# Query pairs of an attention trunk: rotated query in a buffer of its own, roundings on ScalarE, latent factor in two parts, samples interleaved, odd fox periods turn first

## The edit

There are four parts.

**The pairs.** The rotated query gets a buffer `turned[n]`: for pair 0 in the place of a square that is done with, for pairs 1 to 3 in that of `sq_sum`. `turn_cos` writes there and no longer waits for the swap; `take_raw(n)` now waits for the swap and the cosine of the pair before, instead of that pair's residual and small store. `turn_add` ends at the sum; the residual is `rope_rest`, which stands behind the next pair's `take_raw`. The last sum and residual move behind the stage (`last_rope` ahead of the key residuals, `last_rope_rest` behind them, `round_last_rope` on ScalarE behind the key roundings).

**The factor and the key.** `factors` is split into `residuals` (two operations, now in pair 1) and `factors` (two, in pair 2); the scaled latent follows there. GpSimd turns the key ahead of pair 0's sine, and VectorE's sum of the key goes ahead of raw(1). SP stores the latent later and some loads for the samples in another order.

**Roundings on ScalarE.** `round_pair`, `round_keys`, `round_gate` (with the gate's eight scalings) replace GpSimd's `split` for six weight blocks; GpSimd keeps the residual (`rest`).

```diff
+        turned = [r.take("mla_turned0", [P, T], F32, MLA_TOP + 4 * T)] + [at(104832, "turned", [P, T])] * (PAIRS - 1)
...
+            def round_pair(n):
+                j = BLOCKS - 2 + n
+                act.wait_ge(w_loaded[(j + 1) % 2], load_count(j))
+                if n >= 2:
+                    act.wait_ge(full, USES * (n - 1))
+                act.activation(flat(qw_hi[n % 2]), stage[(j + 1) % 2][:, 0:KQ * PW], ACT.Copy).then_inc(next_rounded, 1)
...
             def take_raw(n):
                 if n:
-                    dve.wait_ge(rope_split, n)
-                    dve.wait_ge(few_stored, 16 * n)
+                    dve.wait_ge(swapped, 64 * n)
+                    dve.wait_ge(turned_cos, n)
...
             def turn_cos(n):
-                dve.wait_ge(swapped, 64 * n + 64)
+                if n:
+                    dve.wait_ge(rope_split, n)
+                    dve.wait_ge(few_stored, 16 * n)
                 dve.wait_ge(taken, USES * n + 3)
-                dve.tensor_tensor(raw[:, :], raw[:, :], cos[:, :], ALU.mult).then_inc(turned_cos, 1)
+                dve.tensor_tensor(turned[n][:, :], raw[:, :], cos[:, :], ALU.mult).then_inc(turned_cos, 1)
...
+            def rest(j, hi, lo, w):
+                pool.wait_ge(next_rounded, j - (BLOCKS - 2) + 1)
+                pool.tensor_tensor(lo, stage[(j + 1) % 2][:, 0:w], hi.bitcast(F32), ALU.subtract).then_inc(w_split, 1)
```

```diff
             gate_chunk(0, 2)
             sample_scores()
             scores(0, 0)
-            sample_turns()
+            sample_turns(0)
+            for t in value_blocks(0, 0)[:2]:
+                value_block(0, t)
+            sample_turns(1)
+            sample_turns_own()
+            scores(0, 1)
             sample_mix()
             sample_values()
             pe.wait_ge(s_out_taken, 1)
             for h in range(HEADS):
                 for i in range(8):
+                    if h == i == 0:
+                        value_block(0, value_blocks(0, 0)[2])
+                        turn_probs(0, 0)
+                        continue
...
@@ -662,11 +662,14 @@
                     elif i in (2, 4, 6):
                         values(h, i // 2 - 1)
+                    if i % 2:
+                        turn_probs(h, i)
                     for use in fill[1:] if i == 7 else fill:
                         project(use)
                     if i == 0:
                         small_turn(h)
-                    turn_probs(h, i)
+                    if i % 2 == 0:
+                        turn_probs(h, i)
```

More of the change, by code:

```diff
@@ L1713, in means, with residuals @@
                 dve.tensor_scalar(sq_sum[:, :], sq_sum[:, :], 1.0, EPS, ALU.mult, ALU.add).then_inc(root, 1)
-            def factors(which, factor, scale):
+            def residuals(which, factor):
                 dve.wait_ge(root, 3 * which + 3)
@@ L2363, in _ @@
                 sample_max(g)
+                sample_rescale(g)
             row_max(0, 0)
-            for g in range(2):
-                sample_rescale(g)
             rescale(0, 0)
```

166 lines of the change are left out of this document (108 added, 58 removed).

## The computation

```python
def mla_shared_latent(x, kv_norm, w_dkv, kv_lat_norm, pos):
    ckr = rmsnorm(x, kv_norm) @ w_dkv
    c = rmsnorm(ckr[..., :KV_LORA], kv_lat_norm)
    kr = rope(ckr[..., KV_LORA:][:, :, None, :], pos)[:, :, 0, :]
    return c, kr

p = rmsnorm(x, b_norm[i]) @ b_w_in[i]
q = (rmsnorm(p[..., :Q_LORA], b_q_norm[i]) @ b_w_uq[i]).reshape(
    x.shape[:2] + (B_HEADS, QK_NOPE + QK_ROPE))
o = mla_attend(q[..., :QK_NOPE], rope(q[..., QK_NOPE:], pos))
x = x + (o * jax.nn.silu(p[..., Q_LORA:])) @ b_w_out[i]

def rope(x, pos):
    ...
    x1, x2 = xf[..., :half], xf[..., half:]
    return jnp.concatenate([x1 * cos - x2 * sin, x1 * sin + x2 * cos], axis=-1).astype(x.dtype)
```

## Baseline

| what | us |
|---|---|
| median of 3 runs (1491.1 to 1494.76) | 1491.85 |
| the profiled execution | 1492.32 |
| its span, first to last instruction | 1490.5 |
| PE busy | 1337.8 (90%) |
| VectorE, ScalarE, GpSimd busy | 711.5, 431.3, 541.2 |
| mean granted clock of TensorE | 0.953 of 2.4 GHz |

### Profiler output for the unedited kernel

One profiled execution on the slowest core, in us unless ns is written; L12 is line 12 of the kernel. 1 busy time (PEld: TensorE's weight loads), 2 busy tenths in 40 slices (PEclk: granted clock), 3 DMA queues, 4 the chain that ended last, 5 costly groups with the idle time before them and its releaser, 6 DMA issues. The chain is left out here.

```text
span 1490.5 us, 21940 instructions
## 1 busy us (share of the span) xinstructions
PE 1337.8 (90%) x8651; PEld 1282.4 (86%) x8651; DVE 711.5 (48%) x1350; ACT 431.3 (29%) x807; POOL 541.2 (36%) x578
## 2 busy tenths in 40 slices
PE   6989999999999999868969986889999999996996
PEld 6989999998999899758969986778999989995996
DVE  5446353535353634534322475336666665653213
ACT  5323232223222322322122220124443343432111
POOL 7434334333433443215654557311223122201441
PEclk9999999999999999979979999779999999997998
DMA  5221222221222120045321146702112221004423
GB/s 193 85 92 47 69 62 74 66 69 60 76 65 69 56 80 23 12 138 190 132 99 32 47 135 190 231 19 55 44 42 59 70 60 45 27 12 130 155 72 130
DMA packets 68398, 123.26 MB, mean 83 GB/s; under 512 B 12576, under 2 KB 43936, under 8 KB 68048
## 3 DMA queue, kind: packets, MB, share of 16 engines
q1 hardware_dynamic: 65872, 113.18, 24.0%
q0 software_dynamic: 2432, 8.78, 2.2%
HBM read 82.24 MB, written 36.95 MB: 80 GB/s over the span
## 5 line engine op out<-in xcount | busy, mean ns | idle before, releaser
L79 PE MATMUL psum<-act,fox_slot_hi 128*128 128x358 f32 (+1 forms) x552 | 183.8, 333 | 11.2 <-DVE act L809 11.2
L80 PE MATMUL psum<-act,fox_slot_hi 128*128 128x358 f32 (+1 forms) x552 | 181.2, 328 | 0.0
L81 PE MATMUL psum<-act,fox_slot_lo 128*128 128x358 f32 (+1 forms) x552 | 181.0, 328 | 0.0
L1092 POOL TENSOR_SCALAR fox_rows<-fox_f_keys,fox_f_query 128x144 f32<-128x144 f32 (+3 forms) x64 | 51.5, 805 | 210.1 <-PE psum L618 209.8
L79 PEld LDWEIGHTS psum<-act,fox_slot_hi 128*128 128x128 f32 x552 | 105.2, 191 | 15.6 <-DVE act L809 12.2
L80 PEld LDWEIGHTS psum<-act,fox_slot_hi 128*128 128x128 f32 x552 | 105.1, 190 | 0.1
L81 PEld LDWEIGHTS psum<-act,fox_slot_lo 128*128 128x128 f32 x552 | 104.9, 190 | 0.0
L739 ACT ACTIVATE fox_pT_hi<-psum 128x512 fp32r<-128x512 f32 (+3 forms) x112 | 52.3, 504 | 167.5 <-PE psum L618 167.4
L79 PE MATMUL psum<-fox_slot_hi,act 128*128 128x256 f32 (+1 forms) x288 | 81.7, 284 | 0.0
L80 PE MATMUL psum<-fox_slot_lo,act 128*128 128x256 f32 (+1 forms) x288 | 81.7, 284 | 0.0
L81 PE MATMUL psum<-fox_slot_hi,act 128*128 128x256 f32 (+1 forms) x288 | 81.5, 283 | 0.0
(11 more groups left out here) (385 smaller groups left out, 4042.0 us busy)
## 6 DMA issues: line engine op xcount, KB each, us to landing
fox_x<-in_xT SPq DMA_DIRECT2D x8, 536.0 KB, 9.7
out<-fox_key SPq DMA_DIRECT2D x8, 536.0 KB, 2.7
mix_o_in<-gated SPq DMA_DIRECT2D x8, 536.0 KB, 4.4
mix_resid<-in_xT SPq DMA_DIRECT2D x8, 536.0 KB, 3.8
resid_b<-mix_resid SPq DMA_DIRECT2D x8, 536.0 KB, 2.7
q_nope<-mla_nope SPq DMA_DIRECT2D x8, 536.0 KB, 3.8
mla_query<-q_nope SPq DMA_DIRECT2D x8, 536.0 KB, 5.6
end_o_in<-gated_b SPq DMA_DIRECT2D x8, 536.0 KB, 4.6
```

Of the source, the lines that this page charges most:

```text
L79: pe.matmul(out, lh, rh, start=start and k == 0, stop=False)
L80: pe.matmul(out, lh, rl, start=False, stop=False)
L81: last = pe.matmul(out, ll, rh, start=False, stop=stop and k == n - 1)
L1092: chain(pool.tensor_scalar(row[:, KEY_META:KEY_META + live], f_keys[h % 2][:, 0:live], 1.0, f_query[:, i + 1, h:h + 1], ALU.mult, ALU.add))
```

## Expected

The prediction took PE's idle time, and the stretches of lowered clock after it, as what could be won. Fox heads 11, pairs 19 and samples 4 summed to 34, from 1492.3 to 1458 us, range 1447 to 1473.

## Measured

Change in run time: -3.0%.

The changed kernel takes **1448.46 us** (median of 4 runs, 1444.06 to 1449.67) against 1491.47 before: a ratio of 0.9702, 95% interval 0.9676 to 0.9727. Repeated later on another chip it gave 1447.45 (0.9706, 0.9692 to 0.9719). The profiled execution took 1449.67, its span 1447.9. Forecast were 1458 and a range of 1447 to 1473.

A forecast was written before the change was run, and what follows sets the result against it.

The forecast's parts named there:

- rival B: Pairs: PE alone sets them, no meetings, swaps of 6 us; pairs give 25, samples 7, fox 11: 1449; chance 0.12.
- its sign of 27 to 33: Keys start 27 to 33 us earlier counted from the kernel's start, 19 from the pairs and the fox's 11.
- sine 2 ends: Pairs: GpSimd forms the sine of pair 2 only after the latent's and key weights' residuals, to 907.6.
- meetings of VectorE and GpSimd count in full: Pairs: each engine waits out the other's SBUF instruction; without any meetings the stage would end some 3 us earlier.
- Rival A: Pairs: the stall moves along the chain, three swaps at 3 us more each take 9 of the 19: 1467; chance 0.17.
- Of the 25 waits, 21 lie in heads 0 to 6: Fox heads: value products' waits for `fox_pT_lo` in heads 0 to 6, summing to 8.4 us, go; whole fox gain 11.
- The bound above, 14: Fox heads: upper bound of the gain of 11, all 12.7 us of waits and the small change of rhythm.
- the small change of rhythm behind each: Fox heads: an effect behind each value-product wait, counted with all 12.7 us of waits in the upper bound of 14.
- Rivals C: Fox heads: the 32 odd turns wait w each, 34 less 32 w; slower, 1505 at w = 1.48; chance 0.04.
- D: Fox heads gain nothing, the values' waits come back at turns or scores; pairs and samples as forecast: 1469; chance 0.07.
- 4 was taken of 1 to 8: Samples: gain 4 us, from 1 (third block waits for ScalarE's late order) to 8 (mix at full clock).
- these cost nothing while it is idle: Pairs: roundings moved to ScalarE, 1.10 us per 1072 columns, cost nothing there, since it had idled 19.57 before that row.

The follow-up runs named there:

- the copies: The changed kernel with the two small copies into `rope_own` and `c_own` moved from VectorE to ScalarE; 1447.44 us, ratio 0.9703.
- the last sum later: The changed kernel with `last_rope()` behind the first two key residuals instead of ahead of them; 1450.99 us, ratio 0.9702.
- the other three moves: Changed kernel, last sum later, plus pair 2's sine before the latent's residual, copies on ScalarE, pair 3's nope takes before residual and cosine; 1438.73 us.
- the kernel with sine 2 first: The changed kernel with the sine of pair 2 ahead of the latent's residual on GpSimd, VectorE as it is; 1447.17 us, ratio 0.9693.
- the last kernel: Changed kernel, pair 2's sine first, copies on ScalarE, pair 3's nope takes first, last sum later, `take_nope(2, 0)` ahead of `rope_rest(1)`; 1436.43 us.

## Looking back

### Why the prediction was right, and where it was short

The direction, the range and the place of each gain were right, but the range only just: 1448.46 lies 1.5 us above its lower end and outside the 1452 to 1465 that the forecast gave itself, and keys 38.1 us earlier are more than its sign of 27 to 33. The time fell on that of rival B (1449), but not for its reason: PE did not alone set the pairs, which took 60.5 us from first to last product, where its rate allows 53.

**The pairs: right, step by step.** The trace of the changed kernel, moved by the 18.2 us by which the pairs start earlier, against the forecast's steps:

| step | forecast | measured |
|---|---|---|
| raw of pair 1 taken | 874.5 | 874.3 |
| raw of pair 2 taken | 888.8 | 891.4 |
| latent done | 896.6 | 897.7 |
| its residual ends | 904.4 | 905.0 |
| sine 2 ends | 907.6 | 908.1 |
| raw of pair 3 taken | 910.4 | 910.7 |
| first key product | 916.0 | 915.9 |
| third key chunk | 922.2 | 922.9 |

The one step that was off is raw of pair 2, by the 2.65 of a copy that took 0.16 before and had no term in the sum; less time lost at the next meeting made up for half of it. PE's stop of 1.49 at 879.99 also stood in no step. That meetings of VectorE and GpSimd count in full was the assumption under these steps, and it held: the sum of pair 1 took 3.58, the rest of GpSimd's instruction and its own time. Rival A fell: the three swaps that can be read took 4.3, 7.1 and 7.9 us from issue to sine (840.67 to 844.92, 856.09 to 863.22, 892.56 to 900.47), and none stretched by 3. PE's longest wait before the first key was to be about 5; it is 2.92. The stop ahead of the use before it came as forecast (2.67 for some 3), but that use then ran at half clock, its products 0.30 us apart, and so ended about 1.4 us later than at the full rate. The window of its nine products:

```profile
891.70:894.80 3.10, 3.04 (x9) 2.58 (x9) 3.10 (x6) 3.01 (x10) 0.79 (x2) 0.50 0.41 90
```

It cost nothing, since the key waited for VectorE's take in any case.

**The fox heads: the mechanism right, the term mis-sized.** "Of the 25 waits, 21 lie in heads 0 to 6 and sum to 8.4 us ... these go": they went, and brought 14.6, since each cost 0.16 more than its row and the product behind it 0.10, less the 2 us that went back elsewhere. Head 7, of which 2.5 of 4.3 was given, brought 4.4 (34.2 to 29.8 us from its first transpose of the sample rows). The profiled execution began 1.6 slower, so 17.5 is seen at the end of the stage. The bound above, 14, was too low: it left "the small change of rhythm behind each" to 1.3 us. Rivals C and D fell: no turn waits for the rescaled rows but one of 0.5 and one of 0.4, and the bank waits are 9.5 for 8.9.

**The samples: the upper part of the range.** 4 was taken of 1 to 8, 6.3 came. The condition that the forecast put to its upper end, a mix at full clock because PE idles less, is what the windows show (1.00 for 0.59); it brought 2.2 of the 6.3, the rest came mainly from work that moved out of the line ahead of the mix. The forecast stretch was 23 to 24 us, the measured one 21.3.

**What was counted at nothing.** Behind the keys: 28.4 us from the third key chunk to the second sample maximum before, 28.6 now; right. The reason given, that the small copy of the stored rotation lands no later relative to the keys, was wrong: its load landed 18.0 us behind the first key product, 14.4 before. That cost nothing, as the scores began 9.1 us after it. The roundings: "these cost nothing while it is idle" held for ScalarE, and GpSimd's relief was worth 2.6 at the keys and nothing measurable in the end.

**A reading that was wrong.** The four waits that the prediction takes from the earlier trace rows are not the four longest. The same list has 12.6 us for `end_o_lo`, 11.5 for `mix_o_lo` and 11.2 for `act`, ahead of the 8.9 and the 6.7; they lie outside what was changed, and no term of the sum rests on the ranking.

### What to carry to other kernels

Price a stop of PE by the starts of the matmuls around it, not by the idle time of its row: here 28 short stops cost 13.8 us where the list of waits showed 8.4. Where VectorE and GpSimd both work on SBUF, order a queue so that what frees PSUM stands ahead of what GpSimd can hold; a long row alone is no gain, as the copies showed. A wait taken away can bring another engine's wait forward: with the last sum later, PE met a load that had not landed, and the stop cost more in granted clock behind it than in idle time. With the other three moves the same change met no such stop and the time fell.

### What was not expected of the hardware

- A VectorE copy of 64 x 32 took 2.65 us, one of 128 x 64 took 3.61, to the end of a GpSimd instruction that read SBUF. In the kernel with sine 2 first they took 0.16 and 0.18 while GpSimd stood idle (867.11, 882.50). In the kernel before they took the same (889.72, 889.80) with a GpSimd instruction beside them that had started only just ahead, at 889.71, and took 2.67 for some 2.5: there GpSimd seems to have waited. The Trainium skill, SBUF — State Buffer, section "Who interferes with whom", counts copies among the operations that can use both port pairs, when their operands allow it, and so collide with GpSimd; the prediction took from it only the operations with two inputs. Takes with one input in PSUM ran at 1.40 for three beside the latent's residual (884.53 in the last kernel), as the same section of the Trainium skill has it for at most one input in SBUF.
- The cosine of 6.32 us began by the trace 0.44 ahead of the first GpSimd instruction that held it (891.49, 891.93) and was held through that one and the next, with no turn for VectorE between. Just before, in the same trace, VectorE did get its turn: the residual ended behind the latent's residual, and GpSimd's next took 1.78 (889.07) for 0.72 in the changed kernel. The same section of the Trainium skill says that issue order decides who blocks. The cosine's row is against it, or its start is not the start of its reads, or the store that GpSimd was issuing at 891.38 has a part in it. No run tells these apart.
- A stop of PE ahead of a value product cost 0.16 us beyond the idle time of its row at full clock (0.48 for 0.32 at 304.01), and the product behind it 0.10.
